# Up projections of a two-FFN decoder step: the two token halves of a product taken in turn inside its loop

**Profiler page.** How to read it: one execution, slowest core, us unless ns; L and a number is a source line. 1 busy time by engine, 2 the same in 40 slices (tenths; PEclk the granted TensorE clock), 3 DMA queues, 4 the chain that set the end, 5 groups by cost and what they waited for, 6 DMA issues and landing times. The chain is left out here.

```text
span 2026.7 us, 35665 instructions
## 1 busy us (share of the span) xinstructions
PE 1946.3 (96%) x13771; PEld 1879.7 (93%) x13771; DVE 1183.6 (58%) x1885; ACT 802.8 (40%) x1338; POOL 335.2 (17%) x315
## 2 busy tenths in 40 slices
PE   7699999999999999999999989799999999999997
PEld 5699999999999998988898978799999999999997
DVE  5865555555555354676756686755555555655554
ACT  3732322323344244455546555432332322444443
POOL 0332222222100001012103131222222222000000
PEclk9799999999999999999999989899999999999999
DMA  7122222222498785453343423122222221664743
GB/s 280 42 76 84 74 73 75 74 84 72 132 357 283 234 275 183 139 138 93 95 107 103 124 70 94 54 75 75 72 74 84 73 71 57 232 206 126 232 156 100
DMA packets 279191, 255.82 MB, mean 126 GB/s; under 512 B 12771, under 2 KB 224218, under 8 KB 279082
## 3 DMA queue, kind: packets, MB, share of 16 engines
q1 hardware_dynamic: 278925, 254.35, 39.8%
q10 hardware_dynamic: 164, 0.09, 0.0%
HBM read 224.08 MB, written 30.42 MB: 126 GB/s over the span
## 5 line engine op out<-in xcount | busy, mean ns | idle before, releaser
L634 PE MATMUL banks<-xo,woh 128*128 128x272 f32 x4928 | 944.8, 291 | 35.6 <-DVE xo L1436 18.6
L634 PEld LDWEIGHTS banks<-xo,woh 128*128 128x128 f32 x4928 | 784.1, 191 | 38.1 <-issue 19.8
L634 PE MATMUL banks<-xo,wol 128*128 128x272 f32 x2464 | 718.4, 292 | 0.0
L670 PE MATMUL banks<-ahl,woh 128*128 128x384 f32 (+1 forms) x2112 | 515.9, 327 | 0.6 <-DVE wol L1593 0.4
L634 PEld LDWEIGHTS banks<-xo,wol 128*128 128x128 f32 x2464 | 469.2, 190 | 0.0
L670 PEld LDWEIGHTS banks<-ahl,woh 128*128 128x128 f32 x2112 | 370.1, 188 | 13.3 <-issue 11.3
L670 PE MATMUL banks<-ahl,wol 128*128 128x384 f32 (+1 forms) x1056 | 344.0, 326 | 0.0
L1452 DVE TENSOR_TENSOR pp<-pp,banks 128x544 f32<-128x544 f32 x220 | 154.6, 719 | 213.2 <-PE banks L634 213.1
L1593 DVE TENSOR_TENSOR wol<-ws,woh 128x512 fp32r<-128x512 f32 x264 | 182.8, 696 | 138.0 <-ACT woh L1109 137.0
L1109 ACT ACTIVATE woh<-ws 128x512 fp32r<-128x512 f32 x264 | 164.1, 624 | 164.9 <-PE banks L670 164.4
L579 PE MATMUL banks<-hh,mwh 128*128 128x384 f32 (+1 forms) x600 | 207.0, 345 | 11.2 <-DVE mwl L1431 8.3
(11 more groups left out here) (210 smaller groups left out, 1817.6 us busy)
## 6 DMA issues: line engine op xcount, KB each, us to landing
ws<-in_w_ffn_down SPq DMA_DIRECT2D x264, 256.0 KB, 3.5
ws<-in_w_ffn_up SPq DMA_DIRECT2D x88, 512.0 KB, 4.6
aiD<-in_w_ada SPq DMA_DIRECT2D x112, 256.0 KB, 4.9
ws<-in_w_in SPq DMA_DIRECT2D x51, 512.0 KB, 3.9
hidden<-post SPq DMA_DIRECT2D x88, 272.0 KB, 2.6
araw<-hidden SPq DMA_DIRECT2D x88, 192.0 KB, 4.6
ws<-in_w_out SPq DMA_DIRECT2D x24, 512.0 KB, 3.7
ai<-in_w_ada SPq DMA_DIRECT2D x4, 2048.0 KB, 20.4
```

Source lines behind the costliest of these rows:

```text
L634: mm = pe.matmul(out, w[:, s, P * k:P * (k + 1)], x_operand(h, j, x)[:, k, :], start=(k == 0 and a == 0), stop=(k == 3 and a == 2))
L670: mm = pe.matmul(ps[4 * (p % 2) + m][:, 0:n], l[:, down_slot(s), P * m:P * (m + 1)], ahl[:, k, x, 0:n], start=(k == 0 and a == 0), stop=(k ...
```

**Old kernel.**

| what | value |
|---|---|
| median of 3 runs | 2026.26 us (2024.56 to 2028.35) |
| the profiled execution, first to last instruction | 2026.7 us |
| mean granted TensorE clock | 0.979 |
| PE busy | 1946.3 us (96%), 13771 matmuls |
| PEld busy | 1879.7 us (93%), 13771 loads |
| DVE busy | 1183.6 us (58%) |
| ACT busy | 802.8 us (40%) |
| PE matmuls of L634, the up projections | 4928 on woh, 2464 on wol |
| chain that ended last, PE L634 | 22% of the span |

**Task.**

```python
def rms_norm(x, g):
    y = x * lax.rsqrt(jnp.mean(x * x, axis=-1, keepdims=True) + EPS)
    return y * g

def swiglu(h, w_up, w_down):
    g, u = jnp.split(h @ w_up, 2, axis=-1)      # w_up: 1024 x 5632
    return (jax.nn.silu(g) * u) @ w_down        # w_down: 2816 x 1024

def layer(x, c, ...):                           # 1024 prompt + 64 sample tokens
    sh1, sc1, g1, shm, scm, gm, sh2, sc2, g2 = split(silu(c) @ w_ada + b_ada, 9)
    h = rms_norm(x, ln1) * (1 + sc1) + sh1
    x = x + 0.5 * g1 * swiglu(h, w_f1_up, w_f1_down)
    ...                                         # token mixing: pooling and gated linear attention
    h = rms_norm(x, ln2) * (1 + sc2) + sh2
    x = x + 0.5 * g2 * swiglu(h, w_f2_up, w_f2_down)
    return x, ...
```

**Change tried.** In `up`, the loop over the two halves is moved from outside the loops over depth (k) and parts (a) to inside them. The waits for x of both halves, which exist only in the first block, now stand ahead of the product. The number of matmuls, their operands and the accumulation order within each bank are unchanged; the calls with one half alone issue what they issued before.

```diff
                 s = WSLOT[j]
-                for h in halves:
-                    if first:
+                if first:
+                    for h in halves:
                         pe.wait_ge(x_lo[h], NPR * which + SPLIT_AT[j] + 1)
-                    out = pair(j)[:, h, :]
-                    for k in range(4):
-                        for a, (w, x) in enumerate(((woh, 0), (woh, 1), (wol, 0))):
-                            mm = pe.matmul(out, w[:, s, P * k:P * (k + 1)], x_operand(h, j, x)[:, k, :],
+                for k in range(4):
+                    for a, (w, x) in enumerate(((woh, 0), (woh, 1), (wol, 0))):
+                        for h in halves:
+                            mm = pe.matmul(pair(j)[:, h, :], w[:, s, P * k:P * (k + 1)], x_operand(h, j, x)[:, k, :],
                                            start=(k == 0 and a == 0), stop=(k == 3 and a == 2))
-                    if h:
-                        mm.then_inc(s_m, 1)
+                if 1 in halves:
+                    mm.then_inc(s_m, 1)
```

**After the run.** The kernel needs nearly the same time, 0.41% less.

The kernel after takes 2019.17 us (2016.61 to 2021.43, 6 runs), the kernel before in the same comparison 2025.91 us (2024.04 to 2028.35, 6 runs). The ratio is 0.9959, with a 95% interval of 0.9949 to 0.9969: 0.4% faster. The medians lie 6.7 us apart; the interval allows 6.3 to 10.3 us.

A forecast was written before the change was run, and what follows sets the result against it. The prediction took TensorE alone to set the pace in the up projections, with the distance between matmuls unchanged: 2026 us plus 0 to 3 us of waiting for x gave 2026.5 us, range 2019 to 2033.

The forecast's parts named there:

- TensorE alone sets the pace there: Up projections: two 200 us stretches, 1588 matmuls each, PE always busy at full clock, 125.9 ns from start to start.
- 1 ns a matmul is 7 us: All 7392 matmuls stay, so the end moves only with the distance between neighbours; 1 ns on each would be 7 us.
- neighbours with the same weights are no cheaper: Within pairs on woh and on to wol, steps take about 125 ns each; keeping weights saves nothing, each matmul still loads.
- a change of bank at each step is neither dear nor cheap: Down projections: wol to woh changes bank and weights and takes 0.18 us, against 0.17 us for each step before it.
- banks dearer by 2 ns (2041 us): Each matmul step: a bank switch costs an unseen 2 ns, 7392 times, 15 us, ending at 2041 us; slower had 0.14.
- a gap that closes when neighbours don't share a bank: Between matmuls: 272 columns at 2.4 GHz are 113 ns, so up to 12.6 ns a matmul could go; faster had 0.15.
- the change makes two things frequent: Up projections: neighbours with the same weights, today one step in three, and a change of bank at each step.
- same weights and another bank: Steps keeping weights but changing bank: the only combination the rows before the change don't show; no size given.
- the first blocks might lose up to 3 us to the joint wait for x: Two first blocks: three products wait for both halves; 12 matmuls or 1.5 us delayed in each FFN, 3 us at most.

**Why the prediction was wrong.**

The prediction was 2026.5 us with 0.71 on no change; the kernel took 2019.17 us, 0.4% less (ratio 0.9959, 0.9949 to 0.9969).

**The main cause.** The change alters the order in which TensorE reads its moving operand, and with it the row of start addresses. Counted from the start of its tensor, a moving operand of 272 columns begins 0, 64, 128 or 192 bytes past a multiple of 256, and the step from one matmul to the next depends on that place and on those before it. With every operand of a product placed at 192 bytes the step was 123.3 ns, and at 64 or at 128 bytes 126.7 ns, with weights and banks as before. With only the moving operand put in the new order, and weights and banks left as before, the kernel took 2018.94 us (ratio 0.9963, 0.9949 to 0.9977) and a product of 24 matmuls 3000.0 ns instead of 3026.7 ns. On the 300 products whose order changes that is 8.0 us, and the two passes of up projections were 7.7 us shorter in the profiled executions. Of the 26.7 ns, 16.7 were brought back outright by the new row of starts placed in one half of x alone; the other 10.0 depend on how the product ahead ended and are argued from the same runs.

**That TensorE alone sets the pace there, and 1 ns a matmul is 7 us:** right. Its stretches of 200 us are wholly busy in both kernels and took 1602 or 1603 matmuls instead of 1588. The mean step fell by 1.1 ns. The 7392 hold 192 matmuls whose order doesn't change; 1.1 ns on the other 7200 is the 8.0 us.

**That neighbours with the same weights are no cheaper:** right. With the weights alone in the new order the kernel took 2026.44 us (ratio 0.9999), and every step had the length it had before.

**That a change of bank at each step is neither dear nor cheap:** right for the steps. With the banks alone in the new order a product took 3026.7 ns as before, and the kernel 2027.97 us (ratio 1.0013, 1.0004 to 1.0023; its steps don't explain the 0.1%). With the banks alone put back into the kernel after, a product took 3000.0 ns, and the kernel 2018.01 us. So both stories in which the sum moved, banks dearer by 2 ns (2041 us) and a gap that closes when neighbours don't share a bank, named the wrong part.

**That the change makes two things frequent, neighbours with the same weights and a change of bank at each step:** this is the step that failed. It left out the third thing that the diff reorders, the moving operand. "So neither looks dear or cheap on its own; only both at once (same weights, other bank) is not to be seen there" treated the distance between neighbours as a matter of weights and banks alone, and took the mean of 125.9 ns for a fixed cost. It is the mean of twelve steps between 120 and 130 ns that repeat in each half of a product. One and the same kind of step, from wol to the next woh, differs in the timeline of the kernel before: it is 0.13 us from 300.98 to 301.11 and 0.12 us here:

```profile
301.36 0.29 PE L634 MATMUL banks<-xo,wol 128*128 128x272 f32 x1
301.48 0.42 PE L634 MATMUL banks<-xo,woh 128*128 128x272 f32 x2
```

Rows of 10 ns can't tell that from rounding, but the start times sorted by place in the product show steps of 120.0 and 130.0 ns next to each other, the same in all products. A pattern that holds to the count while the other engines and the DMAs do different things points to the operands of each place. The case that the prediction named as unseen, same weights and another bank, costs nothing beside the new order of the moving operand: the kernel after has it at every second step, the kernel with the moving operand alone nowhere, and both take 3000.0 ns a product. Without the new order of the moving operand that case wasn't run.

**That the first blocks might lose up to 3 us to the joint wait for x:** it cost nothing that can be told. PE's waiting for x rose from 18.6 to 19.5 us in the profiled executions. With the banks alone in the new order, which has this joint wait and the old steps, the two passes of up projections took 486.6 and 488.4 us, against 486.7 and 488.5 us before.

**The range:** its lower end, 2019 us, is 0.2 us under the measured time. It was meant for scatter, so that it still holds this time is luck: no term of the sum led there. A change of 1 ns in a step of 126 ns is 0.8% of the step and moves this kernel by 0.4%, and three rows rounded to 10 ns can't exclude it; the chance of 0.15 on faster was too low for what the rows could show.

**What to carry to other kernels.**

Where TensorE is busy without a gap, a new order of its loops can change three sequences: weights, banks, and moving operand with its start addresses. Ask of each what it does, and sort the trace's start times by place in the loop before a mean is called a fixed cost: a repeating pattern of long and short steps is a reason to move the operands' places in a test kernel. Here 272 float32 columns cost 123.3 ns a step when each began 192 bytes past a multiple of 256, counted from its tensor's start, and 126.7 ns at 64 or 128 bytes, so the padding of a moving tile is worth an experiment when hundreds of microseconds go by at that pace; for other widths, and for another address of the tensor itself, nothing was tried.

**What the runs showed of the hardware.**

- The start of the moving operand within 256 bytes, counted from its tensor's start, sets the step at full clock: 125.3 ns at 0, 126.7 ns at 64 and at 128, 123.3 ns at 192 (272 columns, a weight load for each matmul). A row of mixed starts has its own steps, from 119 to 134 ns in the kernel after, and its opening depends on how the product ahead ended.
- At half the clock the overhead is gone. A cold stretch of the kernel after, first its window with the granted clock of 0.50 (1.2 GHz), then three rows of PE's timeline in it:

```profile
70.70:73.50 2.80, 2.80 (x12) 2.80 (x13) 2.80 (x3) 2.80 (x6) 1.03 (x1) 0.50 0.00 0
```

```profile
71.48 0.66 PE L634 MATMUL banks<-xo,woh 128*128 128x272 f32 x2
...
72.16 0.66 PE L634 MATMUL banks<-xo,woh 128*128 128x272 f32 x2
...
72.84 0.66 PE L634 MATMUL banks<-xo,woh 128*128 128x272 f32 x2
```

  Three steps are 0.68 us. By the start times the 99 such steps that lie wholly in stretches of half clock take 226 or 227 ns each, 226.7 in the mean, whatever their place, and 272 / 1.2 GHz are 226.7 ns. At 2.4 GHz the same 272 columns are 113.3 ns, and the step was 126.1 ns before and 125.0 ns after. All 99 stand in products that are issued for one half at a time, so no reordered product ran at half clock; but as the steps there don't depend on the place, a new order would have nothing to gain.
- The Trainium skill, TensorE: Matmul & The Clock Gate, section "Wait — 56ns, not 53.3ns?", has a start-to-start of exactly N / 1.2 GHz in the cold state and N / 2.4 GHz plus about 2.5 ns in the warm one. The cold part agrees with these 226.7 ns. The warm part doesn't for these float32 matmuls with a weight load each: here the excess was 12.8 ns before, 11.7 ns after and 10.0 to 13.3 ns by start address, and the measurement decides.
